# One group of 328 columns for the second layer's latent, index keys and head weights

## The diff under test

The latent's 256 columns, the keys' 64 and the head weights' 8 become one group of 328 columns, in eight units of two row tiles of the weights, with the activations held and the weights moving (`mul_narrow`). Each such unit is loaded by two transfers. `gI` has three groups where it had four. The result has rows on the partitions, so the row norm is a scale of each partition, and the latent's sums of squares come from ScalarE's accumulation. Keys and latent are turned afterwards on TensorE by transposes with the identity, two blocks and four blocks. The doubling of the keys is done by a copy that reads them twice. The products with `dup`, `ident[64:72]` and `ones` (the latent's) are gone. The later groups of the layer use the other banks, and the constants of the semaphores follow.

```diff
--- before.py
+++ after.py
...
-    gI = Seg(1, [4] * 4, [0, 2, 0, 2])
-    gU = Seg(2, [1] * 4, [0, 0, 2, 0])
+    gI = Seg(1, [8, 4, 4], [0, 2, 0])
+    gU = Seg(2, [1] * 4, [2, 0, 0, 0])
...
-    in_two += [gCv.ub + j for j in range(gCv.U)]
+    in_two += [gI.ub + j for j in range(8)] + [gCv.ub + j for j in range(gCv.U)]
@@ residual() of the first feed-forward block, narrow_next=True @@
+        def narrows(u):
+            return narrow_next and u >= seg.ub + seg.U
+
+        def split_hi(e, u, j):
+            (hi_narrow if narrows(u) else hi)(e, u, j)
+
+        def split_lo(e, u, j):
+            (lo_narrow if narrows(u) else lo)(e, u, j)
@@ odd layer @@
-    idx_cols = (2816, 2048, 2304, 2560)
+    NARROW = 328
+    nat_k, turned_k = kst[:, 0, :], kst[:, 1, :]
+    nat_l, turned_l = vst, PO[:, 1, :].rearrange("p (t s) -> p t s", t=2)
+    l_sums, l_mean, l_root, l_part, l_column = small[:, 28:30], na[:, 4:6], ny[:, 4:6], nt[:, 4:6], small[:, 30:32]
+
+    def narrow_raw(j):
+        return raw[:, j % RING].rearrange("p (k m) c -> p k (m c)", m=2)[:, :, 0:NARROW]
+
+    def narrow_ws(j):
+        return ws[j % RING][:].rearrange("p k h c -> p (k h c)").rearrange("p (k h c) -> p k h c", k=2, h=2)[:, :, :, 0:NARROW]
+
+    def hi_narrow(e, u, j):
+
+        halved = sum(v % RING == j % RING and v <= u for v in in_two)
+        e.wait_ge(s_raw[j % RING], u * 4 + 16 - 4 * (j % RING) + 16 * halved)
+        e.wait_ge(s_mm, u + 1)
+        e.activation(narrow_ws(j)[:, :, 0, :], narrow_raw(j), ACT.Copy).then_inc(s_hi, 1)
+
+    def lo_narrow(e, u, j):
+
+        e.wait_ge(s_hi, u + 1)
+        e.tensor_tensor(narrow_ws(j)[:, :, 1, :], narrow_raw(j), narrow_ws(j)[:, :, 0, :].bitcast(F32), ALU.subtract).then_inc(s_lo, 1)
+
+    def mul_narrow(e, bank, jj, j, first, last):
+
+        w_ = narrow_ws(jj)
+        for kk in (0, 1):
+            for b in (0, 1):
+                xh, xl = (hs[:, 2 * j + kk, h, b * P:(b + 1) * P] for h in (0, 1))
+                for n, (x_, h) in enumerate(((xh, 0), (xh, 1), (xl, 0))):
+                    ins = e.matmul(PG[:, bank + b, 0:NARROW], x_, w_[:, kk, h, :], start=first and kk == 0 and n == 0, stop=last and kk == 1 and n == 2)
+        return ins
 
     def idx_load(e):
-        for k in range(4):
+        rows_ = Wo.rearrange("(t p) n -> p t n", p=P)
+        for j in range(8):
+            e.wait_ge(s_lo, gI.unit(0, j) + 1)
+            for dst, c, n in ((slice(0, UC), 2048, UC), (slice(UC, NARROW), 2816, NARROW - UC)):
+                e.dma_start(narrow_raw(j)[:, :, dst], rows_[:, 2 * j:2 * j + 2, c:c + n]).then_inc(s_raw[j % RING], 16)
+        for k in (1, 2):
             for j in range(4):
-                n = 72 if k == 0 else UC
-                src = Wo.rearrange("(t p) n -> p t n", p=P)[:, UK * j:UK * j + UK, idx_cols[k]:idx_cols[k] + n]
-                e.wait_ge(s_lo, gI.unit(0, 4 * k + j) + 1)
-                e.dma_start(raw[:, j, :, 0:n], src).then_inc(s_raw[j], 16)
+                load(e, gI, 0, 4 * k + 4 + j, cols(Wo, j, 2048 + 256 * k))
+
+    def keys_turn(e):
+
+        w(e, "kin", 1)
+        for b in (0, 1):
+            ins = e.transpose(PO[:, 0, b * P:(b + 1) * P], nat_k[:, b * P:(b + 1) * P], ident[:])
+        ins.then_inc(sem("ki"), 1)
...
+    def latent_mean(e):
+        w(e, "csq", 2)
+        e.tensor_scalar(l_mean, l_sums, 1.0 / S, EPS, ALU.mult, ALU.add).then_inc(sem("cD"), 1)
+
+    def latent_log(e):
+        w(e, "cD", 1)
+        e.activation(l_part, l_mean, ACT.Ln).then_inc(sem("cA"), 1)
+        w(e, "cA", 1)
+        e.activation(l_root, l_part, ACT.Exp, scale=-0.5).then_inc(sem("cA"), 1)
+
+    def latent_root(e):
+        w(e, "cA", 2)
+        e.tensor_tensor(l_part, l_mean, l_root, ALU.mult).then_inc(sem("cD"), 1)
+        w(e, "cD", 2)
+        e.tensor_tensor(l_part, l_part, l_root, ALU.mult).then_inc(sem("cD"), 1)
+        w(e, "cD", 3)
+        e.tensor_scalar(l_part, l_part, -0.5, 1.5, ALU.mult, ALU.add).then_inc(sem("cD"), 1)
+        w(e, "cD", 4)
+        e.tensor_tensor(l_root, l_root, l_part, ALU.mult).then_inc(sem("cD"), 1)
+        w(e, "cD", 5)
+        e.tensor_tensor(l_column, l_root, rnT, ALU.mult).then_inc(sem("cD"), 1)
+
+    def latent_out(e):
+        w(e, "cD", 6)
+        for b in (0, 1):
+            ins = e.activation(nat_l[:, b, :], PG[:, b, 0:S], ACT.Copy, scale=l_column[:, b:b + 1])
+        ins.then_inc(s_drain, 1)
+
+    def latent_turn(e):
+
+        e.wait_ge(s_drain, gI.group(0, 0) + 3)
+        w(e, "n2rn", 1)
+        for t in (0, 1):
+            for b in (0, 1):
+                ins = e.transpose(turned_l[:, t, b * P:(b + 1) * P], nat_l[:, b, t * P:(t + 1) * P], ident[:])
+        ins.then_inc(sem("cT"), 1)
+
+    def latent_hi(e):
+        w(e, "cT", 1)
+        for t in (0, 1):
+            e.activation(cs[:, t, 0, :], turned_l[:, t, :], ACT.Copy, scale=gC[:, t:t + 1]).then_inc(sem("ch"), 1)
+
+    def latent_lo(e):
+        w(e, "cT", 1)
+        w(e, "ch", 2)
+        for t in (0, 1):
+            e.scalar_tensor_tensor(cs[:, t, 1, :], turned_l[:, t, :], gC[:, t:t + 1], cs[:, t, 0, :].bitcast(F32), ALU.mult, ALU.subtract).then_inc(sem("cs"), 1)
...
     def idx_pe(e):
-        def sel():
-            e.wait_ge(s_drain, gI.group(0, 0) + 3)
-            w(e, "dup", 2)
-            e.matmul(PO[:, 0, 0:S], dup[0:64, :], kst[0:64, 0, :], start=True, stop=True)
+        group_pe(e, gI, 0, 0, mul_narrow, {1: lambda: rows_turn(e, "n2", 3, gD0), 4: lambda: spread_pe(e, "n2")}, lambda j: w(e, "n2lo", 2 * j + 2))
+        group_pe(e, gI, 0, 1, T_mul(hs), {0: lambda: keys_turn(e), 2: lambda: latent_turn(e)})
+        group_pe(e, gI, 0, 2, T_mul(hs), {1: lambda: score(e, 0), 3: lambda: score(e, 2)})
+
+    def idx_act(e):
+        def split(e, u, j):
+            (hi_narrow if j < RING else hi)(e, u, j)
+
+        def narrow_out(_):
+            e.wait_ge(s_mm, gI.end(0, 0) + RING)
+            w(e, "n2D", 6)
             for b in (0, 1):
-                ins = e.matmul(PO[:, 1, 8 * b:8 * b + 8], kst[64:P, 0, b * P:(b + 1) * P], ident[64:P, 64:72], start=True, stop=True)
-            ins.then_inc(sem("ki"), 1)
-
-        group_pe(e, gI, 0, 0, lambda e, buf, jj, j, f, l: mul_T(e, buf, jj, UK * j, hs, f, l, tiles=(0,)),
-                 {0: lambda: rows_turn(e, "n2", 3, gD0)}, h_wait=lambda j: w(e, "n2lo", 4 * j + 4))
-        group_pe(e, gI, 0, 1, T_mul(hs), {0: lambda: spread_pe(e, "n2"), 1: sel})
-        group_pe(e, gI, 0, 2, T_mul(hs), {1: lambda: cst_pe(e)})
-        group_pe(e, gI, 0, 3, T_mul(hs), {1: lambda: score(e, 0), 3: lambda: score(e, 2)})
-
-    def idx_act(e):
-        def kic():
-            w(e, "ki", 1)
-            e.activation(kst[:, 1, :], PO[:, 0, 0:S], ACT.Copy).then_inc(sem("kic"), 1)
-            e.activation(wi, PO[:, 1, 0:16], ACT.Copy).then_inc(sem("kic"), 1)
-
-        def square_c():
-            e.wait_ge(s_drain, gI.group(0, 1) + 3)
-            e.activation(sq[:], qst[:, 0], ACT.Square).then_inc(sem("csq"), 1)
-
-        def c_hi():
-            w(e, "cx", 1)
-            for t in (0, 1):
-                e.activation(cs[:, t, 0, :], qst[:, 1, t, :], ACT.Copy, scale=gC[:, t:t + 1]).then_inc(sem("ch"), 1)
-        for k in range(4):
-            hk = ({("early", 0): lambda: rows_hi(e, "n2", 3, 1), 0: lambda: norm_act(e, "n2")}, {2: kic}, {0: square_c, 2: lambda: rstd_act(e, "c"), 3: c_hi}, {1: lambda: (relu(e, 0), relu(e, 1)), 3: lambda: (relu(e, 2), relu(e, 3))})[k]
-            def over(_):
-                if k == 0:
+                v = PG[:, b, 256:320]
+                twice = bass.AP(tensor=v.tensor, offset=v.offset, ap=[list(v.ap[0]), [0, 2], [1, 64]])
+                e.activation(nat_k[:, b * P:(b + 1) * P].rearrange("p (m c) -> p m c", m=2), twice, ACT.Copy, scale=rnT[:, b:b + 1])
+                ins = e.activation(wi[:, 8 * b:8 * b + 8], PG[:, b, 320:328], ACT.Copy, scale=rnT[:, b:b + 1])
+            ins.then_inc(sem("kin"), 1)
+            for b in (0, 1):
+                e.activation(qst[:, 0, b, :], PG[:, b, 0:S], ACT.Square, scale=rnT[:, b:b + 1], accum_out=l_sums[:, b:b + 1]).then_inc(sem("csq"), 1)
+
+        group_side(e, gI, 0, 0, split, narrow_out, {0: lambda: norm_act(e, "n2"), 1: lambda: rows_hi(e, "n2", 3, 1)})
+
+        def over(k):
+            def f(_):
+                if k == 1:
                     w(e, "n2sq", 8)
-                crossing(e, gI, 0, k, 1 if k == 0 else 2)
-            group_side(e, gI, 0, k, hi, over, hk)
+                crossing(e, gI, 0, k)
+            return f
+        group_side(e, gI, 0, 1, hi, over(1), {0: lambda: latent_log(e), 1: lambda: (keys_out(e), latent_out(e)), 3: lambda: latent_hi(e)})
+        group_side(e, gI, 0, 2, hi, over(2), {1: lambda: (relu(e, 0), relu(e, 1)), 3: lambda: (relu(e, 2), relu(e, 3))})
 
     def idx_dve(e):
         def clear():
             w(e, "isc", 1)
             e.memset(sc[0:64, 192:256], NEG).then_inc(sem("isc"), 1)
             e.memset(sc[0:64, 320:384], NEG).then_inc(sem("isc"), 1)
```

(83 more changed lines are left out.)

## What the kernel has to compute

```python
h = rmsnorm(x, attn_norm[layer])
p = h @ odd_w_in[o]
qc, cl, qi, ki, wi = jnp.split(p, [o1, o2, o3, o4], axis=-1)
oc = indexed_sparse_attention(qc, rmsnorm(cl, c_kv_norm[o]), qi, ki, wi, t5_c, c_w_uk[o], c_w_uv[o])
...
rel = jax.nn.relu(jnp.einsum('bqhd,bsd->bqhs', qib, k_idx))
score = jnp.einsum('bqhs,bqh->bqs', rel, wb)
_, sel = lax.top_k(score, k_sel)
```

## The kernel as it stood

| | |
|---|---|
| median time of three runs | 2467.18 us |
| profiled execution, its span | 2465.2 us |
| PE (TensorE) busy | 2458.4 us, 100% |
| DVE (VectorE) busy | 1723.4 us, 70% |
| ACT (ScalarE) busy | 1206.7 us, 49% |
| share of TensorE in the chain that ended last | 95% |
| granted TensorE clock | 9 tenths or more in all 40 slices |

### One profiled run, no edit

One profiled execution on the slowest core, in us unless ns is written; L12 is line 12 of the kernel. 1 busy time (PEld: TensorE's weight loads), 2 busy tenths in 40 slices (PEclk: granted clock), 3 DMA queues, 4 the chain that ended last, 5 costly groups with the idle time before them and its releaser, 6 DMA issues.

```text
span 2465.2 us, 32147 instructions
## 1 busy us (share of the span) xinstructions
PE 2458.4 (100%) x11360; PEld 2039.8 (83%) x11360; DVE 1723.4 (70%) x2633; ACT 1206.7 (49%) x1593; POOL 59.7 (2%) x81
## 2 busy tenths in 40 slices
PE   9999999999999999999999999999999999999999
PEld 8888888888888888888888888888888888888777
DVE  7766786666666665667867666666666566789886
ACT  6454555444444444445554544444444444555774
POOL 1000000000000000000220000000000000100000
PEclk9999999999999999999999999999999999999999
DMA  7555556666666655557545665666665555755454
GB/s 245 183 176 179 176 173 196 195 194 191 194 193 191 194 194 191 195 169 216 165 143 174 194 195 188 196 195 192 192 193 195 192 195 193 223 185 166 150 185 157
DMA packets 284588, 463.17 MB, mean 188 GB/s; under 512 B 18237, under 2 KB 101135, under 8 KB 283976
## 3 DMA queue, kind: packets, MB, share of 16 engines
q1 hardware_dynamic: 282224, 453.64, 57.5%
q0 software_dynamic: 1984, 8.14, 1.0%
q10 hardware_dynamic: 280, 0.08, 0.0%
HBM read 459.65 MB, written 2.14 MB: 187 GB/s over the span
## 4 chain that ended last, share of the span: by engine, by line
PE 95%; DVE 3%; ACT 1%; issue 1%; POOL 0%; DVEq 0%; ACTq 0%; POOLq 0%
PE PG L262 85%; PE PG L238 3%; PE PG L237 1%; DVE ws L214 1%; DVE cacc L1557 1%; PE PO L902 1%; PE PS L845 1%; PE PS L888 0%; PE PG L250 0%; PE PG L271 0%; ACT ws L208 0%; PE PG L1334 0%; PE PS L846 0%; PE PO L903 0%; DVE pT L1227 0%
## 5 line engine op out<-in xcount | busy, mean ns | idle before, releaser
L214 DVE TENSOR_TENSOR ws<-raw,ws 128x1024 fp32r<-128x1024 f32 x859 | 1053.3, 1228 | 668.6 <-ACT ws L208 661.8
L262 PE MATMUL PG<-ws,hs 128*128 128x512 f32 x6336 | 1455.3, 390 | 0.1
L208 ACT ACTIVATE ws<-raw 128x1024 fp32r<-128x1024 f32 x859 | 908.8, 1059 | 1063.6 <-PE PG L262 989.1
L262 PEld LDWEIGHTS PG<-ws,hs 128*128 128x128 f32 x6336 | 1184.8, 188 | 245.8 <-issue 0.3
L262 PE MATMUL PG<-ws,fs 128*128 128x512 f32 x2112 | 479.0, 389 | 0.0
L262 PEld LDWEIGHTS PG<-ws,fs 128*128 128x128 f32 x2112 | 396.4, 188 | 82.3
L262 PE MATMUL PG<-ws,os 128*128 128x512 f32 x1104 | 253.7, 390 | 0.2 <-DVE ws L214 0.2
L262 PEld LDWEIGHTS PG<-ws,os 128*128 128x128 f32 x1104 | 206.5, 188 | 43.2 <-DVE ws L214 0.6
L608 DVE STREAM_TRANSPOSE turnb<-qst 32x256 f32<-32x256 f32 x352 | 153.3, 436 | 7.2
L238 PE MATMUL PG<-hs,ws 128*128 128x512 f32 x368 | 128.9, 393 | 0.0
L1557 DVE SCALAR_TENSOR_TENSOR cacc<-hc,convw,cacc 128x256 f32<-128x256 f32 x232 | 100.1, 488 | 0.0
(11 more groups left out here) (322 smaller groups left out, 922.3 us busy)
## 6 DMA issues: line engine op xcount, KB each, us to landing
raw<-in_w_gate SPq DMA_DIRECT2D x176, 512.0 KB, 3.5
raw<-in_w_up SPq DMA_DIRECT2D x176, 512.0 KB, 3.5
raw<-in_w_down SPq DMA_DIRECT2D x176, 512.0 KB, 3.6
raw<-in_even_w_in SPq DMA_DIRECT2D x128, 256.0 KB, 3.0
raw<-in_w_in SPq DMA_DIRECT2D x52, 512.0 KB, 3.4
raw<-in_odd_w_in SPq DMA_DIRECT2D x44, 512.0 KB, 3.5
raw<-in_even_w_in SPq DMA_DIRECT2D x32, 512.0 KB, 3.8
raw<-in_even_w_out SPq DMA_DIRECT2D x32, 512.0 KB, 4.7
```

The costliest lines, as they stand in the source:

```text
L208: e.activation(ws[j % RING][:, :, 0, :], raw[:, j % RING], ACT.Copy).then_inc(s_hi, 1)
L214: e.tensor_tensor(w[:, :, 1, :], raw[:, j % RING], w[:, :, 0, :].bitcast(F32), ALU.subtract).then_inc(s_lo, 1)
L262: ins = e.matmul(out[:, b, :], x_, w[:, kk, :, h, :], start=first and kk == 0 and n == 0, stop=last and kk == 1 and n == 2)
```

## Expected

TensorE's stream was taken to bound the stage: its first two groups fall from 19.4 to about 15.5 us, later terms cancel, so 3.9 us saved gives 2463.3 us, between 2460.6 and 2466.6, with chance 0.65 of within 0.2%.

## Measured

Run time stayed within half a per cent, down by 0.16%.

The kernel after takes 2463.4 us (median of 20 runs, 2462.74 to 2464.75), the kernel before 2467.07 us beside it (20 runs, 2466.57 to 2467.97). The ratio is 0.9984, with a 95% interval of 0.9978 to 0.999: 3.7 us less, 0.16%.

What follows compares the result with a forecast made beforehand.

Steps and rivals of the forecast that it cites:

- TensorE bounds the stage: From 1109.78 us on, TensorE's matmuls follow almost without a gap; its time for the stage's first two groups counts, little else.
- Two groups at 19.4 us become one at 15.5 us: The stage's first two groups, 19.4 us before, become one narrow group of about 15.5 us: 3.9 us less.
- A matmul of 328 columns: In the narrow group, each costs 0.145 us by its share of columns; the 96 take 14.0 to 14.2 us.
- x's turning: Turning of x on TensorE in the stage's first groups, put at 1.09 us.
- the 48 old pairs: Before, in the first two groups: 48 pairs of a 512-column and a 256-column matmul, about 16.6 us.
- A change of held operand costs 0.128 us at 256 columns: Twenty-four 256-column matmuls in a row cost 0.128 us each; so changing the held operand does not bind at 328 columns.
- The latent's products with ones (0.86 us) and the six transposes (0.8 us) cancel: In the later groups, the latent's product with ones goes (0.86 us) and six transposes come (0.8 us): no net change.
- The doubling of the keys costs TensorE time: Listed within the 19.4 us of the first two groups before, without a size of its own.
- The latent's serial way takes 6 to 8 us and hides under about 8: The latent's way through ScalarE and VectorE, put at 6 to 8 us, hides under about 8 us of TensorE work.
- the danger named for the other side: Serial chain from narrow group's end to turned latent outlasts eight microseconds; TensorE waits some 5 us, about 2469 us; slower: 0.07.
- The transfers become more even and do no harm: Transfers, at 344 GB/s before with TensorE still fully busy, become more even with longer narrow units.

## Looking back

### Why the prediction was right

The prediction was 2463.3 us, within 0.2%; measured were 2463.4 us, beside 2467.07 before. The main cause is that TensorE's stream in the latent and key groups became shorter, on the path that sets the end: the part that computes latent, keys and head weights went from 19.42 us to 15.71, and everything behind it kept its length within 0.3 us. Of the 3.71 us, 2.4 are columns: 96 matmuls stand there before and after, but they moved 384 columns on average and now move 328. Another 0.76 us are the products that doubled the keys, and 0.56 are waits and restarts of TensorE in the old first group.

- *TensorE bounds the stage, its time alone counts, and the chain that ended last runs through it.* Right for most of the 3.7 us, but not for 5.3 us at the stage's start before: there the chain ran through VectorE and ScalarE, which prepared the last rows of `hs`, and TensorE lost 0.31 us waiting for them. The longer group needs those rows later, so this wait went too; no run moved those rows alone. Cutting the splits of the kernel before to half the columns left it at 2467.35 us against 2467.26. Moving 384 columns in place of 328 in the narrow group made that group 2.3 us longer in the trace, and the whole about 1.8 us slower.
- *Two groups at 19.4 us become one at 15.5 us.* Measured 15.71. A matmul of 328 columns was put at 0.145 us and cost 0.150, and 96 of them 14.4 us where 14.0 to 14.2 was said. The saving is 3.71 us in place of 3.9. Two smaller terms were off: x's turning was put at 1.09 us, the length of its row, and costs 0.87; the 48 old pairs were put at 16.6 us, though 0.227 us and half of that give 16.3, and took 16.8. The second did not enter the forecast, since 19.4 was read from the rows as a whole. The Trainium skill, page "TensorE: Matmul & The Clock Gate", section "Back-to-back issue gap", gives columns/2.4 + 2.5 ns for a single warm matmul by itself, an estimate of 139 ns at 328 columns; in the stream here the trace shows 150, and the measurement decides.
- *A change of held operand costs 0.128 us at 256 columns.* This was taken from the 24 matmuls of another stage. In the narrow group itself 256 columns cost 0.120 us. The conclusion, that it does not bind at 328, held.
- *The latent's products with ones (0.86 us) and the six transposes (0.8 us) cancel.* Right: the transposes took 0.22 + 0.60 us, and from the narrow group's end to the next stage it is 25.23 us after, 25.17 before.
- *The doubling of the keys costs TensorE time.* It was in the 19.4 us without a number of its own. With its products left out of the kernel before, the two groups fell to 18.66 us, so it was 0.76.
- *The latent's serial way takes 6 to 8 us and hides under about 8.* The length was right and the start was not. From ScalarE's first instruction on the narrow group's result (1127.75 us) to the end of the scaled copy (1134.74 us) it took 7.0 us, three splits of weights within it. But TensorE had finished the group at about 1126.2 us, and ScalarE was still in an earlier place of its order: it waited 1.04 us for a transfer of weights and then split that unit. So the way took 8.5 us from the group's end, and TensorE's work above it was hardly longer than that. The prediction gave its range without a sum and had no term for this start. The latent's transposes took 0.60 us where they take 0.44 with the copy done in time, so about 0.16 us was lost; that it was no more is in part luck. With the transposes asked for one unit earlier, TensorE waited 2.8 us and lost 1.4 more to the clock, 4.2 in all (2467.64 us): the danger named for the other side is that close.
- *The transfers become more even and do no harm.* No row shows them more even: 344 to 347 GB/s where 344 was read before. They did almost no harm, but they were no reserve either. ScalarE waited 3.45 us for the last narrow unit, and in the kernel before 4.47 us for the unit that was late there. With 256 columns moving, the narrow group could be 2.7 us shorter (13.0 us, measured where no wait is in it), yet the kernel took 2463.09 us, 0.3 less, and the trace is 0.02 us shorter from the group's start to the next stage, as TensorE then waited 1.20, 0.59 and 0.39 us for splits and their products. Those waits vanished when the 2 MB transfer of the third attention's bias, which runs beside the narrow group, was moved behind it, which shows whose they were; the kernel then took 2467.05 us, for the bias then collided with the next group's weights and TensorE waited 4.25 us for the latent's copy.

So the change took what TensorE's stream had to give at this place, and just about all of it: the next microsecond saved in this group is not a microsecond of time. Whether the transfers of 288 bytes a row (the 72 columns) matter to that limit was not tried.

### What to carry to other kernels

Where one engine is busy without a gap, price a change by that engine's start-to-start distances at the sizes it will have, and count its small side products in full. Then ask how far behind the second path runs: here, after the change, it had just caught up, so the gain of 3.7 us was real and the next 2.7 us of saved matmuls brought 0.3 at most. A step hooked behind a serial chain should be placed by the chain's measured end, with the in-order work of its engines and the transfers that this work waits for counted in. One unit too early cost 4.2 us here, 2.8 of waiting and 1.4 at half the clock.

### What the runs showed of the hardware

- Start to start, with a new held operand each time, a matmul cost 0.120 us at 256 columns, 0.150 at 328, 0.175 at 384, and 0.227 at 512 (9.99 us for the 44 just ahead of this stage in the kernel before). That is the columns at 2.4 GHz (0.107, 0.137, 0.160, 0.213) and 13 to 15 ns more, at every size: an estimate of 14 ns for each matmul, so by these four sizes few long ones are cheaper than many short ones.
- A pair of 256 and 512 columns cost 0.347 us in some stretches and 0.353 in others of the same kernel (in the kernel before, 15 pairs from 1123.77 to 1128.97 us and 7 from 1120.12 to 1122.59). What sets the level is open.
- With the latent's transposes one unit earlier, TensorE, busy without a gap before, was idle for 2.8 us up to 1134.79 us. The granted clock read 0.69 from 1134 to 1136 us, 0.50 (1.2 GHz) in the next two and 0.96 in the two behind. With 256 columns and the bias moved it was idle for 4.4 us up to 1136.64, and the clock read 0.50 from 1136 to 1140. With 256 columns alone it waited 1.20, 0.59 and 0.39 us between 1121 and 1129 us, and the clock read 1.00 throughout.
- One 2 MB transfer delays whichever weight loads run beside it. With 256 columns, ScalarE waited 3.1 us for the last unit of the narrow group with the transfer beside that group, and 5.1 us for a 512 KB unit of the next group with the transfer there.
